# Attention queries rotated without their norm, with the norm as the scale of the exponential

### What is the reference?

```python
def axial_gqa(q, k, v, q_norm, k_norm):
    B, S, _ = q.shape
    q = rmsnorm(q.reshape(B, S, N_Q_HEADS, HEAD_DIM), q_norm)      # 8 heads of 64
    k = rmsnorm(k.reshape(B, S, N_KV_HEADS, HEAD_DIM), k_norm)     # 2 heads of 64
    cos, sin = axial_angles(S)
    q = apply_rope(q, cos, sin)
    k = apply_rope(k, cos, sin)
    ...
        s = jnp.einsum('bkgqd,bksd->bkgqs', qblk, k).astype(jnp.float32)
        p = jax.nn.softmax(s, axis=-1).astype(v.dtype)
        return jnp.einsum('bkgqs,bksd->bkgqd', p, v)

def block_layer(x, ...):
    z = rmsnorm(x, norm_mix_pre) @ w_in
    aq, ak, av, mq, mk, mv, mo, gate_pre, ga, gm = jnp.split(z, idx, axis=-1)
    a_out = axial_gqa(aq, ak, av, q_norm, k_norm) @ w_attn_o
    m_out = bidir_mlstm(mq, mk, mv, mo, gate_pre, b_if, mlstm_norm) @ w_mlstm_o
    merged = sigmoid(ga) * a_out + sigmoid(gm) * m_out
    ...   # output projection, norm, then a gated MLP with a width-3 convolution
```

### What does the change do?

The normalisation of the queries on VectorE goes: they are rotated as they were copied, and the factor `q_rs` becomes the scale of the exponential. The sign of the scores and of the key mask is turned, VectorE takes a maximum, and GpSimd multiplies it by minus the factor for the bias (`shift`). Ahead of the loop the order of ScalarE's and VectorE's lists changes: the weight splits of `mq` 1 and 2 come earlier, the query sums come after the rotations, ScalarE copies the first two `mq` jobs out of their banks (`copy_raw`) before they are scaled. TensorE makes the second scores after the third `mq` job instead of before. GpSimd's gate scalings are interleaved with the shifts, and `half_gain` and the gating of `sig_o` follow the last of them. The late transfers (`reset`, `triangles`, ...) wait for the query sums.

```diff
@@ SyncE
                     sp.wait_ge(k_odd_done, 2)
+                    sp.wait_ge(q_summed, 2)
@@ GpSimd
-            pool.wait_ge(late_in, 16 * 7)
-            step.mark(pool.tensor_scalar(half_gain[:, :], m_gain[:, :], 0.5, None, ALU.mult))
...
+            def shift_by(u):
+
+                h, t = divmod(u, 2)
+                pool.wait_ge(highest, u + 1)
+                pool.wait_ge(q_rooted, t + 1)
+                pool.tensor_scalar(shift[0:QT, u:u + 1], most[0:QT, u:u + 1], q_rs[0:QT, t, h:h + 1], -1.0, ALU.mult,
+                                   ALU.mult).then_inc(shifted, 1)
+
             pool.wait_ge(rows_kept, 1)
-            for j in range(JOB["mo", 0, 0], JOB["ga", 2, 0]):
-                scale_gate(j)
+            for u in range(2 * NQ):
+                shift_by(u)
+                for j in attention_jobs(u - 3) if u > 2 else ():
+                    if JOBS[j][0] != "mq":
+                        scale_gate(j)
+            pool.wait_ge(late_in, 16 * 7)
+            step.mark(pool.tensor_scalar(half_gain[:, :], m_gain[:, :], 0.5, None, ALU.mult))
@@ ScalarE
+            def copy_raw(n):
+                act.wait_ge(job_done, JOB["mq", n, 0] + 1)
+                act.activation(mq_raw[:, n, :], job_bank(JOB["mq", n, 0]), ACT.Copy).then_inc(mq_copied, 1)
...
             repeat_keys(0)
+            high(CHUNK["mq", 1])
+            high(CHUNK["mq", 2])
             for t in range(2):
                 copy_queries(t)
+            keep_keys(0)
+            repeat_keys(1)
             for t in range(2):
                 square_queries(t)
-            high(CHUNK["mq", 1])
-            keep_keys(0)
+            repeat_queries(0)
+            keep_keys(1)
+            copy_raw(0)
             keep_gates(0)
-            repeat_keys(1)
+            repeat_queries(1)
+            copy_raw(1)
+            keep_queries(0)
+            keep_queries(1)
             keep_gates(1)
-            keep_keys(1)
-            repeat_queries(0)
-            keep_job(0)
-            high(CHUNK["mq", 2])
-            repeat_queries(1)
-            keep_queries(0)
-            keep_job(1)
-            keep_queries(1)
             high(CHUNK["mq", 3])
-            high(CHUNK["mo", 0])
...
-                act.wait_ge(lowest, u + 1)
+                h, t = divmod(u, 2)
+                act.wait_ge(shifted, u + 1)
...
-                               scale=-1.0, bias=low[0:QT, u:u + 1], accum_out=p_sum[0:QT, u:u + 1]).then_inc(exped, 1)
+                               scale=q_rs[0:QT, t, h:h + 1], bias=shift[0:QT, u:u + 1], accum_out=p_sum[0:QT, u:u + 1]).then_inc(exped, 1)
...
             exponential(0)
+            for n in range(MQ_EARLY):
+                keep_job(JOB["mq", n, 0])
+            high(CHUNK["mo", 0])
             high(CHUNK["mo", 1])
@@ VectorE
+            lower(CHUNK["mq", 1])
...
-                dve.wait_ge(q_rooted, t + 1)
-                dve.tensor_tensor(q_n[0:QT, t, :, :], q_n[0:QT, t, :, :], q_rs[0:QT, t, :].unsqueeze(2).to_broadcast([QT, NQ, HEAD]),
-                                  ALU.mult).then_inc(q_normed, 1)
+                dve.wait_ge(q_copied, t + 1)
                 dve.wait_ge(q_tables, 4)
-                dve.wait_ge(q_normed, t + 1)
...
             turn_keys(1)
             keep_values(1)
+            turn_queries(0)
+            keep_keys(0)
+            turn_queries(1)
+            keep_keys(1)
             query_sums(0)
-            query_sums(1)
-            keep_keys(0)
-            lower(CHUNK["mq", 1])
-            turn_queries(0)
-            dve.wait_ge(rows_kept, 1)
-            scale_queries(0)
-            keep_keys(1)
-            turn_queries(1)
-            keep_job(0)
-            scale_queries(1)
+            keep_queries(0)
             lower(CHUNK["mq", 2])
-            keep_queries(0)
-            keep_queries(1)
-            keep_job(1)
...
-            least(0)
+            greatest(0)
+            keep_queries(1)
+            query_sums(1)
+            dve.wait_ge(rows_kept, 1)
+            scale_queries(0)
+            scale_queries(1)
             lower(CHUNK["mq", 3])
-            least(1)
+            greatest(1)
+            for n in range(MQ_EARLY):
+                keep_job(JOB["mq", n, 0])
             lower(CHUNK["mo", 0])
             lower(CHUNK["mo", 1])
@@ TensorE
-            pe.wait_ge(mq_scaled, MQ_EARLY)
+            pe.wait_ge(mq_copied, MQ_EARLY)
             scores(0)
-            scores(1)
             for j, kt in attention_fill(0):
                 unit(j, kt)
+            scores(1)
```

More of the change, by code:

```diff
@@ L257, in encoder_block @@
     q_ss, q_ms, q_rs = (fx.take(f"q_{n}", [P, 2, NQ]) for n in ("ss", "ms", "rs"))
-    low, p_sum, p_inv = (fx.take(f"att_{n}", [P, 2 * NQ]) for n in ("low", "sum", "inv"))
+    most, shift, p_sum, p_inv = (fx.take(f"att_{n}", [P, 2 * NQ]) for n in ("most", "shift", "sum", "inv"))
     den = fx.take("m_den", [P, 3, 4])
@@ L272, in encoder_block @@
     k_sq, k_n = (xr.take(n, [P, 2, BATCH, NKV, HEAD]) for n in ("k_sq", "k_n"))
-    q_sq = xr.take("q_sq", [P, 2, NQ, HEAD])
     xr = region("x")
@@ L276, in encoder_block @@
         "q_odd", [P, 2, 2, NQ, HEAD // 2])
+    q_sq = xr.take("q_sq", [P, 2, NQ, HEAD])
     xr = region("x")
@@ L386, in encoder_block @@
         aq_used, k_repeated, gates_turned = sem("aq_used"), sem("k_repeated"), sem("gates_turned")
-        mq_scaled, gate_scaled = sem("mq_scaled"), sem("gate_scaled")
+        mq_copied, mq_scaled, gate_scaled = sem("mq_copied"), sem("mq_scaled"), sem("gate_scaled")
         k_tables, q_tables = sem("k_tables"), sem("q_tables")
         q_copied, q_squared, q_summed, q_rooted = sem("q_copied"), sem("q_squared"), sem("q_summed"), sem("q_rooted")
-        q_normed, q_even_done, q_odd_done, q_turned = sem("q_normed"), sem("q_even_done"), sem("q_odd_done"), sem("q_turned")
+        shifted, q_even_done, q_odd_done, q_turned = sem("shifted"), sem("q_even_done"), sem("q_odd_done"), sem("q_turned")
         q_repeated, q_hi_done, q_split, q_repeated_hi = sem("q_repeated"), sem("q_hi_done"), sem("q_split"), sem("q_repeated_hi")
@@ L394, in encoder_block @@
         o_tanhed, ga_tanhed = sem("o_tanhed"), sem("ga_tanhed")
-        scored, lowest, exped, p_turned = sem("scored"), sem("lowest"), sem("exped"), sem("p_turned")
+        scored, highest, exped, p_turned = sem("scored"), sem("highest"), sem("exped"), sem("p_turned")
         p_hi_done, p_split, weighed, o_done = sem("p_hi_done"), sem("p_split"), sem("weighed"), sem("o_done")
@@ L614, in _ @@
                                    ALU.mult).then_inc(o_gated, 1)
-            scale_gate(JOB["ga", 2, 0])
             pool.wait_ge(g_scans, 8)
@@ L910, in _ @@
                     gate_log(2)
-                if u > 1 and JOB["mo", MH - 1, 0] in attention_jobs(u - 2):
+                if u > 2 and JOB["mo", MH - 1, 0] in attention_jobs(u - 3):
                     output_gate()
@@ L1196, in _ @@
             dve.wait_ge(const_in, 96)
-            step.mark(dve.tensor_scalar(q_gain[:, :], q_gain[:, :], -Q_SCALE, None, ALU.mult))
+            step.mark(dve.tensor_scalar(q_gain[:, :], q_gain[:, :], Q_SCALE, None, ALU.mult))
             for e in range(2):
@@ L1227, in scale_queries @@
             def scale_queries(n):
-                dve.wait_ge(job_done, JOB["mq", n, 0] + 1)
-                if n >= 2:
+                raw_n, src = mq_raw[:, n % 2, :], job_bank(JOB["mq", n, 0])
+                if n < MQ_EARLY:
+                    dve.wait_ge(mq_copied, n + 1)
+                    src = raw_n
+                else:
+                    dve.wait_ge(job_done, JOB["mq", n, 0] + 1)
                     dve.wait_ge(job_hi, n - 1)
                     dve.wait_ge(job_lo, n - 1)
-                dve.tensor_tensor(mq_raw[:, n % 2, :], job_bank(JOB["mq", n, 0]), x_row_rs[:, :], ALU.mult).then_inc(mq_scaled, 1)
+                dve.tensor_tensor(raw_n, src, x_row_rs[:, :], ALU.mult).then_inc(mq_scaled, 1)
             def keep_job(j):
@@ L1312, in _, with greatest @@
             keep_values(1)
+            turn_queries(0)
+            keep_keys(0)
+            turn_queries(1)
+            keep_keys(1)
             query_sums(0)
-            query_sums(1)
-            keep_keys(0)
-            lower(CHUNK["mq", 1])
-            turn_queries(0)
-            dve.wait_ge(rows_kept, 1)
-            scale_queries(0)
-            keep_keys(1)
-            turn_queries(1)
-            keep_job(0)
-            scale_queries(1)
+            keep_queries(0)
             lower(CHUNK["mq", 2])
-            keep_queries(0)
-            keep_queries(1)
-            keep_job(1)
-            def least(u):
+            def greatest(u):
                 b = u % 2
                 dve.wait_ge(scored, u + 1)
-                dve.tensor_reduce(low[0:QT, u:u + 1], ps[0:QT, 2 * b:2 * b + 2, :].rearrange("p b n -> p (b n)"),
-                                  AX_X, ALU.min).then_inc(lowest, 1)
```

(8 more changed lines are left out.)

### What did one profiled run look like?

The page is one execution under the profiler, slowest core; times in us unless marked ns, Lnnn a source line. Parts: engine busy times, 40 slices in busy tenths (PEclk is TensorE's granted clock), DMA queues, the critical chain, the costliest instruction groups (busy, mean ns, idle before and its releaser), DMA issues.

```text
span 532.7 us, 8443 instructions; the slowest of 8 cores (525.2 to 532.7 us)
## 1 busy us (share of the span) xinstructions
PE 493.2 (93%) x3138; PEld 443.3 (83%) x3138; DVE 389.6 (73%) x710; ACT 300.1 (56%) x542; POOL 52.6 (10%) x74
## 2 busy tenths in 40 slices
PE   4599868999999999999998999959999999999995
PEld 4598757899999888998888998749889888998893
DVE  3596897799972425565879887786877787778775
ACT  7567676866654325433647565565655655565552
POOL 0003401000224000132022100020000000000000
PEclk9898979999999999999999999978999999999999
DMA  6563234122241003100184476725666667665632
GB/s 182 173 233 120 80 103 151 42 79 81 75 150 41 0 1 115 45 2 1 39 237 138 148 209 220 229 90 186 205 218 214 196 207 222 201 209 201 226 126 65
DMA packets 22472, 72.69 MB, mean 136 GB/s; under 512 B 3759, under 2 KB 4023, under 8 KB 22432
## 3 DMA queue, kind: packets, MB, share of 16 engines
q1 hardware_dynamic: 21568, 69.17, 40.7%
q0 software_dynamic: 864, 2.99, 2.1%
HBM read 71.29 MB, written 0.86 MB: 135 GB/s over the span
## 4 chain that ended last, share of the span: by engine, by line
PE 73%; DMA 9%; DVE 8%; ACT 4%; issue 3%; POOL 1%; SPq 0%; DVEq 0%; POOLq 0%; ACTq 0%
PE ps L213 17%; PE ps L205 12%; PE ps L207 12%; PE ps L206 12%; PE ps L214 8%; DMA w_raw<-in_weights 6%; DMA x_in_t<-in_x_t 3%; DVE w_lo L1119 3%; PE ps L1900 3%; PE ps L1888 2%; ACT w_hi L686 2%; PE ps L1879 2%; PE ps L1902 1%; PE ps L1880 1%; PE ps L1989 1%
## 5 line engine op out<-in xcount | busy, mean ns | idle before, releaser
L1119 DVE TENSOR_TENSOR w_lo<-w_raw,w_hi 128x1024 fp32r<-128x1024 f32 (+3 forms) x125 | 147.2, 1181 | 50.1 <-ACT w_hi L686 49.0
L213 PE MATMUL ps<-h,w_hi 128*128 128x416 f32 x512 | 159.5, 371 | 3.4 <-issue 1.8
L686 ACT ACTIVATE w_hi<-w_raw 128x1024 fp32r<-128x1024 f32 (+3 forms) x125 | 127.4, 1022 | 35.0 <-DMA w_raw<-in_weights 19.9
L214 PE MATMUL ps<-h,w_lo 128*128 128x208 f32 x512 | 133.4, 260 | 0.0
L213 PEld LDWEIGHTS ps<-h,w_hi 128*128 128x128 f32 x512 | 97.5, 191 | 7.5 <-issue 5.0
L214 PEld LDWEIGHTS ps<-h,w_lo 128*128 128x128 f32 x512 | 99.1, 194 | 1.3
L205 PE MATMUL ps<-w_hi,h 128*128 128x512 f32 (+3 forms) x208 | 75.0, 361 | 13.4 <-DVE w_lo L1119 7.6
L206 PE MATMUL ps<-w_hi,h 128*128 128x512 f32 (+3 forms) x208 | 74.0, 356 | 0.0
L207 PE MATMUL ps<-w_lo,h 128*128 128x512 f32 (+3 forms) x208 | 73.9, 356 | 0.0
L205 PEld LDWEIGHTS ps<-w_hi,h 128*128 128x128 f32 (+1 forms) x208 | 41.3, 199 | 18.8 <-issue 8.8
L207 PEld LDWEIGHTS ps<-w_lo,h 128*128 128x128 f32 (+1 forms) x208 | 41.2, 198 | 5.4
(11 more groups left out here) (258 smaller groups left out, 972.7 us busy)
## 6 DMA issues: line engine op xcount, KB each, us to landing
w_raw<-in_weights SPq DMA_DIRECT2D x114, 512.0 KB, 4.1
x_in_t<-in_x_t SPq DMA_DIRECT2D x7, 512.0 KB, 7.1
w_raw<-in_weights SPq DMA_DIRECT2D x8, 256.0 KB, 3.2
negA<-negA_scratch POOLq DMA_DIRECT2D x1, 832.0 KB, 5.0
x_own<-in_x_rows POOLq DMA_DIRECT2D x1, 832.0 KB, 9.6
out_y<-y_n SPq DMA_DIRECT2D x4, 208.0 KB
w_raw<-in_weights SPq DMA_DIRECT2D x2, 408.0 KB, 10.1
x_in_t<-in_x_t SPq DMA_DIRECT2D x2, 256.0 KB, 4.4
```

Of the source, the lines that this page charges most:

```text
L213: pe.matmul(out, w_hi, x, start=first, stop=False, skip_group_check=True)
L214: return pe.matmul(out[:, 0, :], w_lo, x[:, 0, :], start=False, stop=last, skip_group_check=True)
L686: act.activation(w_hi[:, c % RING, 0:width(c)], raw[:, c % RAW, 0:width(c)], ACT.Copy).then_inc(w_hi_done, 1)
L1119: dve.tensor_tensor(w_lo[:, c % RING, 0:n], raw[:, c % RAW, 0:n], w_hi[:, c % RING, 0:n].bitcast(F32), ALU.subtract).then_inc(w_split, 1)
```

### How long did it take before?

| | before |
|---|---|
| median of 3 runs | 533.11 us (531.57 to 534.74) |
| profiled execution's own time | 534.86 us |
| its span, slowest core (6) | 532.7 us |
| spans of the 8 cores | 525.2 to 532.7 us |
| TensorE / VectorE / ScalarE / GpSimd busy | 493.2 / 389.6 / 300.1 / 52.6 us |
| minimum of 104x1024 scores on VectorE | 1.22 us |
| power of 104x1 on GpSimd, mean of 6 | 0.697 us |
| half_gain, 128x4, on GpSimd | 2.24 us |
| last query projection ends, first exponential starts | 57.4, 77.4 us |

### What was predicted before the run?

Ahead of the loop, VectorE and the chain from query rows to scores were taken to set the pace. About 4 us of 533.1 would reach the loop and stay, giving 529.0 us, range 525.0 to 532.5.

### Faster or slower?

Change in run time: +1.3%.

The kernel after takes 539.96 us (median) against 532.36 us before on the same chip, a ratio of 1.013 with a 95% interval of 1.0085 to 1.0175. The medians are of all executions, while the ratios leave out slow ones, in which one die took longer at a lower clock, so a ratio is not quite the quotient of two medians. The forecast was 529.0 us, 525.0 to 532.5.

A forecast was written before the change was run, and what follows sets the result against it.

The forecast's parts named there:

- TensorE is not the limit ahead of the loop: Between query projection and steady loop, VectorE and the query-to-scores chain set the pace; TensorE busy 13.4 of 20 us.
- the new order starts the scores earlier: Ahead of the loop: second group of query transpositions at about 66.5 us instead of 71.8, scores at 68.5.
- the first exponential and what hangs on it follow: At the loop's start: first transposition of probabilities at about 75 us instead of 81.2, after ScalarE's late gate copy.
- TensorE idles some 3 us before the second step: Second step waits for the first pT split behind VectorE's queue: at 79.6 us against 83.8.
- from there TensorE is nearly always busy, so the gain should stay: From the second step on: the about 4 us gained ahead of the loop should last to the end.
- the head's gain: Time gained ahead of the attention loop: about 4 us of 533.1 were to reach the loop.
- GpSimd's link fits into the slack: In each exponential: GpSimd's shift, roughly 0.7 us, fits the 2 to 3 us between reduction and exponential.
- The other way out: Over 16 loop steps: slow GpSimd instruction, late exponentials, longer low clock, ending at 537 us; slower by over 0.5%: 0.08.

### Why was the prediction wrong?

**The main cause of the 1.3% is TensorE's clock.** The change shortens the way to the first scores, and then leaves TensorE idle until the second exponential, for 2.6 to 4.0 us on seven cores and 1.1 us on one; on five of eight cores the granted clock is 0.50 for the whole stretch from 80 to 90 us, and the way from the first to the sixth exponential takes 3.4 to 5.6 us longer than on the other three (28.5 us there, 25.4 to 25.9 us before the change). With that wait filled by fourteen unused matmuls and nothing else changed, the kernel took 532.46 us, a ratio to the kernel before of 0.9985 (0.9956 to 1.0014) in place of 1.013, and all eight cores kept a clock of 1.00 from 70 to 110 us. What GpSimd's part costs in the later steps, 2.2 us, was still in that time, and made up for by the earlier start.

The Trainium skill's page "TensorE: Matmul & The Clock Gate" (Part 1) says that throttled is the default state of the array's clock and that activity releases it. The traces agree: on the core with the longest wait, 4.0 us, the clock of 0.50 follows that wait, and it is 1.00 once the wait is filled.

Point by point:

- **That TensorE is not the limit ahead of the loop, and that the new order starts the scores earlier: right.** TensorE was busy for 13.4 of 20 us there. The first scores come 11.1 to 11.9 us behind the end of the query projection, for 16.8 to 17.4 before; 11.2 had been forecast.
- **That the first exponential and what hangs on it follow: missed.** The first transposition of probabilities had been put 17.7 us behind the end of the query projection; it came at 18.9 to 20.5 us (23.6 to 24.3 before); on the slowest core at 19.6 us, behind a first exponential at 17.6 us. GpSimd executes in order, and its list held the second tile's power, which waits for sums that VectorE makes behind the first maximum, ahead of the first shift. On the slowest core the first maximum was done at 65.3 us of the span and the shift ran from 69.1 to 69.3 us. With TensorE's wait filled and the shift on VectorE the first exponential started at 14.2 us on seven cores.
- **That TensorE idles some 3 us before the second step: right in size, by luck, and its price was left out.** This is the step that failed. The idle time had been put down to the split of the first transposed probabilities; measured was a wait for the second exponential, which comes late through GpSimd and through the second scores behind the third query job. The sum took those 3 us as time lost once, and then held that "from there TensorE is nearly always busy, so the gain should stay". Busy it was, 10.00 of 10 us from 80 to 90, at half the clock: 49 matmuls on the slowest core, where that of the kernel before had made 73. The profile of before had shown a clock of 0.66 behind a wait of 3.3 us; the same price had to be put on the wait that the new order makes. Of the head's gain nothing was left at the sixth exponential on three cores, and 5 to 6 us had been lost on five. As the time is that of the slowest core, the five count.
- **That GpSimd's link fits into the slack: right for the wait in the later steps, wrong for the first exponential and for what it does to VectorE.** 2 to 3 us had been put between a reduction and its exponential. In the kernel before it was 1.4 to 4.0 us from the second exponential on, and 0.04 us at most at the first. From the seventh exponential on each shift of after was done 0.12 to 1.89 us early, so ScalarE never waited for it. Two prices were missed. A shift alone takes 0.26 us, less than the 0.7 that was forecast, but beside VectorE's weight splits 1.17, and 2.87 us in the worst case. And the gate scalings, now queued behind the shifts, fall on VectorE's scans and stretch six of them by 0.49 to 0.67 us. The last ten steps took 49.1 us for 46.9. With the link and GpSimd's new order alone, put into the kernel before, they took 48.95 us and the whole 1.0108 times the time (1.0054 to 1.0163); with TensorE's wait filled, the shift on VectorE and the scalings back in place, 47.8 us.

  The Trainium skill's page "SBUF — State Buffer" (Who interferes with whom) says that a VectorE instruction with two inputs in SBUF contends with a GpSimd instruction that reads SBUF, and that issue order decides who blocks. The traces agree on the contention: the shift that starts 0.2 us after a split ends with it, and the scan is longer by about the time of the scaling (0.63 us alone). Which of the two waits does not follow the starts in the profile: a scan that starts at 114.94 us is stretched from 1.27 to 1.77 us, and the scaling that starts at 115.01 us keeps its 0.63 us.
- **That moving the second scores behind the third query job is harmless: not priced at all.** With the second scores put back ahead of that job, and nothing else changed, the ratio was 1.0071 (1.0036 to 1.0107) for 1.013 (1.0085 to 1.0175). The wait for the second exponential shrank to 1.7 us or less, but a wait of 2.4 us for the second tile's split queries came ahead of it, and on three of eight cores the clock was still down to 0.50 to 0.62 between 80 and 90 us. The order has a part in the loss; by the times alone the intervals overlap.
- **The other way out was named, at 537 us: GpSimd's small instruction takes over 2 us, each exponential comes a third of a microsecond late, the low clock lasts longer.** Slower by over 0.5% had been given a chance of 0.08. The longer low clock came. A shift took over 2 us once, on three cores; the later steps lost 0.22 us each, but through the stretched scans, not through late shifts. The forecast of 0.7 us went by the mean of GpSimd's powers, not by what runs on VectorE beside them. Nor was over 2 us the size of a small instruction: `half_gain`, the model for it, took 2.24 us beside VectorE's splits before, and 0.24 us without them after.

With both losses removed (wait filled, shift on VectorE, scalings back), the reordered kernel took 532.12 us against 533.93 us, 0.9952 (0.9912 to 0.9991). Its second step began 22.5 us behind the end of the query projection on the core read, where 22.3 had been forecast and the slowest core of before had 26.5. So that kernel is some 0.5% faster than before, where 0.8% had been forecast, and the clock and GpSimd's part cost the kernel as changed some 1.8% (1.013 / 0.9952). Whether the 0.5% come from the norm's removal and the new order alone is not shown: the kernel before, with fourteen unused matmuls in a wait of its own, gave 0.997 (0.9936 to 1.0004), and the two intervals overlap. How the later 2.2 us split between the shifts and the moved scalings was not tried apart.

### What carries over to other kernels?

When an order is changed, list TensorE's waits anew and price each gap of some microseconds twice: the gap, and the work behind it at the lower clock, on the core that has it worst. Before a small instruction goes to GpSimd, look at what VectorE runs at that moment, and at what stands ahead of it in GpSimd's own list; its duration alone says little, and a long one in the trace may itself be such a collision. If a gap can't be closed, matmuls that nobody reads can pay for themselves, as they did here in one of the two kernels tried.

### What did the runs show that was not expected?

- The same kernel in the same execution splits its cores into two groups, by the clock: the stage behind the attention loop begins 102.5 to 102.7 us behind the end of the query projection on three cores, 107.7 to 108.6 us on five. Which cores belong to which group changes: in another execution cores 0, 1, 5 and 6 had the lowest mean clocks (0.959 to 0.962) and the longest spans.
- Adding 3.4 us of TensorE work made the kernel 1.4% faster (1.013 to 0.9985), while fourteen such matmuls in the kernel before left a low stretch on all eight cores, on one as late as 80 to 90 us, and gave 0.997 (0.9936 to 1.0004).
- One GpSimd instruction on 104x1 elements takes 0.26 us alone, and 1.17 or 2.87 us beside VectorE's splits. The same shift takes 0.21 us on VectorE and 0.28 us on ScalarE, where it stands in the way of the exponential.
